# Two steps of each attention unit moved from behind a projection group to its middle, on TensorE

## The chip, the cores and the metric
The kernel runs on one core of one Trainium2 chip. The metric is the device time of one execution in microseconds (us), as the median of several runs. Five engines work side by side and meet at semaphores: TensorE (PE; its weight loads are PEld), VectorE (DVE), ScalarE (ACT), GpSimd (POOL) and the queue of DMA issues (SP).

## The reference
A decoder trunk of two layers on 1024 prompt tokens and 32 sample tokens, 1024 wide. What matters here is one layer, cut to its core:

```python
def branch_inputs(x, g_norm, w_in, pos):
    z = rmsnorm(x, g_norm) @ w_in
    q, k, v, ga, bg, cg, hc, gc = jnp.split(z, SPLITS, axis=-1)
    q = rope(q.reshape(b, t, N_HEADS, HEAD_DIM), pos)
    ...
    return q, k, v, ga, bg, cg * hc, gc

def attn_prompt(q, k, v, sink):          # blocks of 128 queries, window 128
    ...
    s = jnp.einsum('bnqhgd,bnkhd->bnhgqk', qb, kk, preferred_element_type=jnp.float32) * SCALE
    s = jnp.where(valid[None, :, None, None], s, NEG)
    p = sink_softmax(s, sink...)
    o = jnp.einsum('bnhgqk,bnkhd->bnqhgd', p.astype(vv.dtype), vv)

def branch_output(x, o_attn, ga, bg, conv_out, gc, w_out, p_i, w_pg, w_pp):
    mix = jnp.concatenate([o_attn * jax.nn.silu(ga), bg * conv_out * jax.nn.silu(gc)], axis=-1)
    x = x + mix @ w_out
    return x + jax.nn.sigmoid(x @ w_pg) * (p_i @ w_pp)
```

## The kernel before
Tokens lie along the free dimension in three chunks of 352, and float32 products are made of three matmuls with split weights and split activations. The input projection of a layer runs in 78 slots (26 weight tiles of 128 columns, three chunks each); a slot is one group of 24 matmuls of 128x352 into one of four PSUM banks, which VectorE then evicts. The attention of the prompt is cut into 16 units (8 blocks of 128 queries, 2 key heads), which start 2 or 3 slots apart from slot 26 on; a unit puts its scores on TensorE at its slot 0, the transposes of its probabilities at slot 4 and its values product at slot 6, all of them behind that slot's group. In between, VectorE and ScalarE make the softmax, and GpSimd masks the transposed probabilities. Each engine runs its instructions in program order; VectorE evicts a slot's group before it takes the scores of a unit of the same slot, and it takes the low part of the transposed probabilities out of PSUM before TensorE may write the next unit's there. Slots of the kind `hc` carry the convolution on VectorE behind their eviction.

Of the kernel before, what the change touches and what calls it, by code (L numbers as in the profile page):

```python
# [34 lines left out]
def hybrid_trunk(nc, x_prompt, x_sample, cache_k, cache_v, state_conv, p_prompt, p_sample, g_norm, w_in,  # L35
# [8 lines left out]
    KT = D // P  # L44
# [46 lines left out]
    def decode_at(slot, d):  # L91

        return [g for g in range(2) if D0 + 3 * g + d == slot]
# [41 lines left out]
    with ExitStack() as ctx:  # L135
# [134 lines left out]
        def cols(c):  # L270
            return slice(c * CH, (c + 1) * CH)
# [157 lines left out]

        @block.tensor  # L430
        def _(pe):
            def group(g, w, x, tiles, cs, waits=None, last=None):

                out = ring[:, g % 4, 0:CH]
                if g >= 4:
                    pe.wait_ge(free[g % 4], g // 4)
                n = len(tiles)
                for i, (kw, kx) in enumerate(tiles):
                    if waits:
                        pe.wait_ge(*waits(i))  # L440
                    for wp, xp in ((0, 0), (0, 1), (1, 0)):
                        mm = nc.tensor.matmul(out, ws[:, w % 2, wp, kw, :], x[:, xp, kx, cs],  # L442
                                              start=(i == 0 and wp == 0 and xp == 0), stop=(i == n - 1 and wp == 1))
                mm.then_inc(group_done, 1)
# [143 lines left out]
            for l in range(DEPTH):  # L588
                xa, mx = act[l % 2], act[1 - l % 2]
                m = 1 - l % 2  # L590
                g0 = l * GROUPS
                for f in range(NA):
                    w = l * FT + f
                    for c in range(NCH):
                        s = NCH * f + c
                        if l == 0 and f == 0:

                            for b in range(3 * c + 3 if c else 0, min(3 * c + 6, NB + 1)):
                                turn_x(b)
                            pe.wait_ge(S["x_lo"], 3 * c + 3)  # L600
                        pe.wait_ge(w_lo, w + 1)
                        waits = None
                        if l and f == 0:

                            waits = lambda i, c=c: (S["out_split"], (l - 1) * B_SLOTS + NCH * i + c + 1)
                        group(g0 + s, w, xa, [(k, k) for k in range(KT)], cols(c), waits)
                        if s == 0 and l:
                            norm_sums(l * NSQ)
                        if s == BCAST[min(l, 1)]:
                            broadcast(l)  # L610
                        if s == KC_TURN:
                            pe.wait_ge(S["kc_in"], 16 * (l + 1))
                            pe.wait_ge(S["rb_done"], 3 * (l + 1))
                            for b in range(DB):
                                mm = nc.tensor.transpose(pS[:, b * P:(b + 1) * P], kside[:, b, :], ident[:])
                            mm.then_inc(S["kc_turned"], 1)
                        if s == SC_TURN:
                            pe.wait_ge(S["sc_in"], 16 * (l + 1))
                            for j in range(4):
                                mm = nc.tensor.transpose(pO[:, j * 2 * DB:(j + 1) * 2 * DB], comb[0:2 * DB, j, :],  # L620
                                                         ident[0:2 * DB, 0:2 * DB])
                            mm.then_inc(S["sc_turned"], 1)
                        if s == V_TURN:
                            for g in range(g0 + 15, g0 + 18):
                                pe.wait_ge(free[g % 4], uses(g % 4, g + 1))
                            pe.wait_ge(S["kc_taken"], l + 1)
                            pe.wait_ge(S["sc_taken"], l + 1)
                            for b in range(NB):
                                nc.tensor.transpose(pS[:, b * P:(b + 1) * P], vraw[:, b * P:(b + 1) * P], ident[:])
                            mm = nc.tensor.transpose(pO[0:NS, 0:P], vraw[:, SEQ:T], ident[:])  # L630
                            mm.then_inc(S["v_turned"], 1)
                        for g in decode_at(s, 4):
                            decode_pv(l, g)
                        for u in at_slot(s, pv=6):
                            pv(l, u)
                        for g in decode_at(s, 3):
                            decode_turn(l, g)
                        for u in at_slot(s, turn=4):
                            turn(l, u)
                        for g in decode_at(s, 1):  # L640
                            decode_scores(l, g)
                        for u in at_slot(s, scores=0):
                            scores(l, u)
                        if s == D0:
                            decode_cache(l)
                        if s == TAILS:

                            pe.wait_ge(S["tail_ready"], 4 * (l + 1))
                            pe.wait_ge(S["scores_taken"], (2 * NB + 2) * (l + 1))
                            for j in range(4):  # L650
                                nc.tensor.transpose(pS[0:2 + NS, j * P:(j + 1) * P], utail[:, j, :], ident[:])
                            nc.tensor.transpose(pS[:, 512:512 + P], kT[:, SEQ - P:SEQ], ident[:])
                            mm = nc.tensor.transpose(pS[0:NS, 640:640 + P], kT[:, SEQ:T], ident[:])
                            mm.then_inc(S["tail_turned"], 1)

                g0 += A_SLOTS
                for f in range(KT):
                    w = l * FT + NA + f
                    pe.wait_ge(w_lo, w + 1)
                    for c in range(NCH):  # L660
                        waits = None
                        if f == 0:
                            waits = lambda i, c=c: (S["mix_split"], l * B_SLOTS + NCH * i + c + 1)
                        group(g0 + NCH * f + c, w, mx, [(k, k) for k in (4, 5, 6, 7, 0, 1, 2, 3)], cols(c), waits)
                        if c == 0 and f in P_TURNS:

                            i = P_TURNS.index(f)
                            pe.wait_ge(S["p_in"], 16 * (3 * l + i + 1))
                            if i == 0:
                                pe.wait_ge(S["tail_taken"], 3 * (l + 1))  # L670
                            else:
                                pe.wait_ge(S["p_hi"], 3 * l + i)
                                pe.wait_ge(S["p_lo"], 3 * l + i)
                            for k in range(KP):
                                for b in range(4 if i < 2 else 1):
                                    n = P if i < 2 else NS
                                    mm = nc.tensor.transpose(pS[:, k * 512 + b * P:k * 512 + b * P + n],
                                                             pn[0:n, b, k * P:(k + 1) * P], ident[0:n, 0:n])
                            mm.then_inc(S["p_turned2"], 1)

                g0 += B_SLOTS
                for f in range(KT):
                    w = l * FT + NA + KT + f
                    pe.wait_ge(w_lo, w + 1)
                    for c in range(NCH):
                        s = NCH * f + c
                        if s == 0:
                            pe.wait_ge(S["p_hi"], 3 * (l + 1))
                            pe.wait_ge(S["p_lo"], 3 * (l + 1))
                        group(g0 + 2 * s, w, pT, [(KT + k, k) for k in range(KP)], cols(c))  # L690
                        waits = None
                        if f == 0:
                            waits = lambda i, c=c: (S["mid_split"], l * B_SLOTS + NCH * i + c + 1)
                        group(g0 + 2 * s + 1, w, xa, [(k, k) for k in range(KT)], cols(c), waits)
                        if l == DEPTH - 1 and s == B_SLOTS - 2:
                            last_sums(0)
                            turn_y(0)
                            pe.wait_ge(S["mean_done"], DEPTH + 1)
                            turn_y(1)
# [672 lines left out]
```

## Time and profile before

| | before |
|---|---|
| median of 3 runs | 1164.19 us (1162.62 to 1164.29) |
| profiled execution | 1162.91 us, its span 1161.0 us |
| PE busy | 1138.4 us (98%) |
| DVE / ACT / POOL busy | 678.6 / 488.4 / 481.1 us |
| granted TensorE clock | 1.00 |
| PE's longest named waits | 12.4 us for the first input, 2.7 us for GpSimd's masks |

The busy time of an engine leaves out its waits. In a timeline, each row is a run of like instructions: start, duration, engine, line, operation, tiles and shapes, count, and in brackets the idle time before it and what ended that.

### The profile page before, as it was taken

The numbers are of one execution on the slowest core, as the hardware profiler recorded it, in microseconds if no ns is written. First come the engines' busy times: TensorE is split into PE (matmuls) and PEld (weight loads), VectorE is DVE, ScalarE is ACT, GpSimd is POOL, SyncE is SP. The second block draws the span as 40 slices with busy tenths as digits, with TensorE's granted clock in tenths as the row PEclk, the third lists the DMA queues.
The fourth block names the chain that finished last, engine by engine and source line by source line (L and its number), as shares of the span: only waits on it lengthen the run. The fifth ranks groups of instructions, "written<-read, shape, count | busy, mean of one in ns | idle before, by whom it ended". The sixth has DMA issues, their size and how long they took to land.

```text
span 1161.0 us, 18804 instructions
## 1 busy us (share of the span) xinstructions
PE 1138.4 (98%) x7288; PEld 1122.2 (97%) x7288; DVE 678.6 (58%) x1262; ACT 488.4 (42%) x1097; POOL 481.1 (41%) x655
## 2 busy tenths in 40 slices
PE   5999999999999999999999999999999999999997
PEld 5999999999999999999999999999999999999997
DVE  2453868787854444466634476878785544444444
ACT  5311556666553222333321146575755322233334
POOL 3634445656562323222434434465656423222220
PEclk9999999999999999999999999999999999999999
DMA  8632110111122211111063211111111211211103
GB/s 211 183 91 56 38 52 21 37 38 37 38 55 62 63 49 46 56 49 50 21 183 89 78 38 37 38 37 38 37 38 37 62 55 57 64 46 46 46 2 150
DMA packets 127953, 70.44 MB, mean 61 GB/s; under 512 B 43157, under 2 KB 123861, under 8 KB 127833
## 3 DMA queue, kind: packets, MB, share of 16 engines
q1 hardware_dynamic: 122400, 61.33, 18.6%
q10 hardware_dynamic: 5464, 7.92, 2.8%
q8 instruction: 58, 0.95, 0.3%
q14 instruction: 31, 0.25, 0.1%
HBM read 59.10 MB, written 6.76 MB: 57 GB/s over the span
## 4 chain that ended last, share of the span: by engine, by line
PE 83%; DVE 8%; ACT 5%; issue 2%; DMA 1%; POOL 1%; ACTq 0%; DVEq 0%
PE ring L442 76%; PE aux L480 1%; PE aux L456 1%; DVE yc L1238 1%; DMA xnat<-in_x_prompt_dram 1%; DVE st L1111 1%; ACT comb L794 1%; ACT ptcp L794 1%; PE aux L465 1%; DVE qst L1139 1%; DVE st L1115 1%; DVE kst L1142 1%; DVE ptcp L1109 1%; ACT ptcp L867 1%; DVE yc L1236 1%
## 5 line engine op out<-in xcount | busy, mean ns | idle before, releaser
L442 PE MATMUL ring<-act,ws 128*128 128x352 f32 x6048 | 993.6, 322 | 0.6 <-DVE kT L1183 0.3
L442 PEld LDWEIGHTS ring<-act,ws 128*128 128x128 f32 x6048 | 965.1, 188 | 2.7 <-DVE act L1013 0.5
L425 POOL TENSOR_TENSOR ws<-stage,ws 128x256 fp32r<-128x256 f32 x352 | 277.6, 820 | 535.2 <-ACT ws L726 535.2
L735 ACT ACTIVATE act<-tmp 128x352 fp32r<-128x352 f32 x120 | 59.7, 497 | 233.8 <-DVE tmp L1274 143.7
L419 POOL TENSOR_TENSOR stage<-stage,gT 128x256 f32<-128x256 f32 x208 | 133.6, 672 | 23.0 <-DMA stage<-in_w_in_dram 12.2
L726 ACT ACTIVATE ws<-stage 128x1024 fp32r<-128x1024 f32 (+1 forms) x84 | 91.5, 1090 | 94.1 <-PE ring L442 78.1
L1006 DVE TENSOR_TENSOR act<-tmp,act 128x352 fp32r<-128x352 f32 x120 | 70.4, 586 | 52.9 <-ACT act L735 52.1
L1300 DVE TENSOR_TENSOR tmp<-ring,gate 128x352 f32<-128x352 f32 x48 | 25.2, 524 | 83.5 <-ACT gate L942 83.5
L398 POOL TENSOR_SCALAR_AFFINE_SELECT pw<-pw 128x512 fp32r<-128x512 f32 x56 | 37.3, 669 | 79.7 <-ACT pw L872 75.3
L1272 DVE TENSOR_TENSOR tmp<-ring,act 128x352 f32<-128x352 f32 x48 | 25.2, 525 | 66.9 <-PE ring L442 66.9
L442 PE MATMUL ring<-pT,ws 128*128 128x352 f32 x288 | 53.7, 322 | 0.0
L942 ACT ACTIVATE gate<-ring 128x352 f32<-128x352 f32 x48 | 22.3, 465 | 62.5 <-PE ring L442 62.5
L442 PEld LDWEIGHTS ring<-pT,ws 128*128 128x128 f32 x288 | 47.2, 188 | 0.0
L856 ACT ACTIVATE gate<-gate 128x352 f32<-128x352 f32 x48 | 23.8, 496 | 51.5 <-DVE gate L1190 27.1
L794 ACT ACTIVATE comb<-comb,st 128x128 f32<-128x128 f32 x64 | 25.0, 391 | 46.1 <-DVE st L1115 46.1
L794 ACT ACTIVATE ptcp<-ptcp,st 128x128 f32<-128x128 f32 x64 | 25.0, 391 | 40.6 <-DVE st L1115 40.6
L1238 DVE SCALAR_TENSOR_TENSOR yc<-up,cwT,yc 128x352 f32<-128x352 f32 (+1 forms) x48 | 36.6, 762 | 1.7
L1183 DVE TENSOR_TENSOR raw<-ring,rb 128x352 f32<-128x352 f32 x24 | 12.5, 522 | 41.6 <-PE ring L442 41.6
L456 PE MATMUL aux<-kst,qst 128*128 128x256 f32 (+1 forms) x256 | 35.9, 283 | 0.0
L401 POOL TENSOR_SCALAR_AFFINE_SELECT pw<-pw 128x1024 fp32r<-128x1024 f32 x28 | 33.9, 1212 | 1.9
L456 PEld LDWEIGHTS aux<-kst,qst 128*128 128x128 f32 x256 | 33.5, 190 | 0.0
L1139 DVE TENSOR_TENSOR qst<-raw,qst 64x512 fp32r<-64x512 f32 x32 | 25.9, 810 | 12.0 <-ACT kst L807 11.3
(191 smaller groups left out, 998.0 us busy)
## 6 DMA issues: line engine op xcount, KB each, us to landing
stage<-in_w_in_dram SPq DMA_DIRECT2D x36, 512.0 KB, 3.8
stage<-in_w_in_dram SPq DMA_DIRECT2D x32, 256.0 KB, 3.8
stage<-in_w_pg_dram SPq DMA_DIRECT2D x16, 512.0 KB, 3.7
rot<-raw ACTq DMA_DIRECT2D x32, 132.0 KB, 2.4
stage<-in_w_out_dram SPq DMA_DIRECT2D x32, 128.0 KB, 2.9
stage<-in_w_out_dram SPq DMA_DIRECT2D x16, 256.0 KB, 3.1
out_dram<-xnat SPq DMA_DIRECT2D x6, 512.0 KB, 3.2
xnat<-in_x_prompt_dram SPq DMA_DIRECT2D x4, 512.0 KB, 7.7
```

Of the source, the lines that this page charges most:

```text
L398: pool.affine_select(out=halves[:, 0, own], in_=halves[:, 1, own], fill=0.0, base=0, pattern=[[0, 4], [1, P]], **cur).then_inc(S["masked"], 1)
L401: pool.affine_select(out=halves[:, 1], in_=halves[:, 1], fill=0.0, base=0, pattern=[[0, 8], [-1, P]], **prev).then_inc(S["masked"], 1)
L419: scaled = nc.gpsimd.tensor_tensor(part, part, gT[:, l, k:k + 2].rearrange("p (k a) -> p k a", a=1) .to_broadcast([P, 2, P]), ALU.mult)
L425: rest = nc.gpsimd.tensor_tensor(ws[:, s, 1, k:k + 2, :], stage[:, s, k:k + 2, :], ws[:, s, 0, k:k + 2, :].bitcast(F32), ALU.subtract)
L442: mm = nc.tensor.matmul(out, ws[:, w % 2, wp, kw, :], x[:, xp, kx, cs], start=(i == 0 and wp == 0 and xp == 0), stop=(i == n - 1 and wp == 1))
L456: mm = nc.tensor.matmul(pS4[:, t, keys], qst[:, g, t, :], kst[:, g, part, keys], start=(part == 0), stop=(part == 1))
L726: nc.scalar.activation(ws[:, w % 2, 0, 0:n, :], stage[:, w % 2, 0:n, :], ACT.Copy).then_inc(w_hi, 1)
L735: nc.scalar.activation(dst, tmp[:, s % 2, :], ACT.Copy).then_inc(S["hi_out"], 1)
L794: nc.scalar.activation(cb[:, t, :], cb[:, t, :], ACT.Exp, bias=st[:, 1, t:t + 1], scale=SCALE, accum_out=st[:, 4, t:t + 1]).then_inc(S["ex ...
L1006: V.tensor_tensor(dst, tmp[:, s % 2, :], hi.bitcast(F32), ALU.subtract).then_inc(done, 1)
L1139: V.tensor_tensor(qst[other, gg, :, :], raw[m][own, :, tok], qst[own, gg, :, :].bitcast(F32), ALU.subtract).then_inc(S["qk_lo"], 1)
L1238: link(V.scalar_tensor_tensor(ytmp[:, c, 0:n], up[:, c * CH + i:c * CH + i + n], w3[i], ytmp[:, c, 0:n], ALU.mult, ALU.add))
```

## The change
A group takes a function that it calls after half of its tiles, 12 of 24 matmuls. In the input projection that function holds the transposes of the decode and prompt units (`decode_turn`, `turn`) and the prompt units' scores (`scores`) of the slot; the values products and all else stay behind the group. The other engines' programs are as they were.

```diff
-            def group(g, w, x, tiles, cs, waits=None, last=None):
+            def group(g, w, x, tiles, cs, waits=None, halfway=None):
...
                 for i, (kw, kx) in enumerate(tiles):
+                    if halfway and 2 * i == n:
+                        halfway()
                     if waits:
                         pe.wait_ge(*waits(i))
...
-                        group(g0 + s, w, xa, [(k, k) for k in range(KT)], cols(c), waits)
+
+                        def units():
+
+                            for g in decode_at(s, 3):
+                                decode_turn(l, g)
+                            for u in at_slot(s, turn=4):
+                                turn(l, u)
+                            for u in at_slot(s, scores=0):
+                                scores(l, u)
+
+                        group(g0 + s, w, xa, [(k, k) for k in range(KT)], cols(c), waits, units)
...
                         for u in at_slot(s, pv=6):
                             pv(l, u)
-                        for g in decode_at(s, 3):
-                            decode_turn(l, g)
-                        for u in at_slot(s, turn=4):
-                            turn(l, u)
                         for g in decode_at(s, 1):
                             decode_scores(l, g)
-                        for u in at_slot(s, scores=0):
-                            scores(l, u)
```

## Rows read from the trace of the kernel before

**Rows 1.** Busy time by stretch: the attention units of layer 0 and of layer 1.
```profile
core 0: us, PE busy (x) PEld busy (x) DVE busy (x) ACT busy (x) POOL busy (x), PEclk, DMA share, GB/s
...
130.00:330.00 200.00, 198.59 (x1276) 193.53 (x1275) 155.19 (x324) 128.47 (x351) 112.51 (x148) 1.00 0.14 38
...
700.00:890.00 190.00, 188.57 (x1211) 183.59 (x1209) 146.09 (x296) 121.64 (x339) 111.23 (x146) 1.00 0.14 37
```

**Rows 2.** Timeline of PE, from the scores of slot 45 to the values product of slot 51.
```profile
228.19 1.11 PE L456 MATMUL aux<-kst,qst 128*128 128x256 f32 x8
...
252.85 3.98 PE L442 MATMUL ring<-act,ws 128*128 128x352 f32 x24
256.67 0.87 PE L480 MATMUL aux<-pw,vsb 128*128 128x512 f32 x2
258.48 0.73 PE L480 MATMUL aux<-pw,vsa 128*128 128x512 f32 x2 [0.94 <-POOL pw L401]
```

**Rows 3.** Timeline of DVE: the eviction of slot 45, and the low part in slot 50.
```profile
228.38 0.53 DVE L1188 TENSOR_TENSOR tmp<-ring,rb 128x352 f32<-128x352 f32 x1 [0.60 <-PE ring L442]
...
255.36 0.69 DVE L1150 TENSOR_TENSOR pw<-aux,pw 128x512 fp32r<-128x512 f32 x1
```

## The prediction
> TensorE bounds the kernel where the change acts: it is busy for 198.59 of 200 us and 188.57 of 190 us in the stretches of the attention units, at the full granted clock [rows 1]. The change removes no matmul, so only its idle time can move: 1.41 + 1.43 = 2.84 us by these rows, somewhat more in truth, since the modelled end of a matmul hides part of a wait. The worst wait is the values product of slot 51, which begins at 256.67 us but whose second pair starts only at 258.48 us, released by a GpSimd mask [rows 2].
>
> That mask is late because VectorE's work for the scores and convolutions of slots 45 to 47 piles up. The pile begins with the eviction at 228.38 us, which TensorE's group released after 0.60 us of idleness [rows 3]. Today the 1.11 us of scores come behind that group [rows 2]; afterwards they lie inside it, so the group ends, and the pile starts, about 0.9 us later. Nor does the moved transpose start freely: the middle of the group at 252.85 us is about 254.8 us, but VectorE takes the low part out of that PSUM bank until 255.36 + 0.69 = 256.05 us [rows 2, 3]. TensorE would stop there for about 1.2 us, 2 us with the later pile, instead of at the values product, which then finds its masks made.
>
> I expect the wait to change its place and to grow by 0.5 to 0.9 us in each of three such piles per layer, six in all: 3 to 5 us, less some 0.5 us of smaller waits that the transposes, now ahead of the values product, cover. The sum is 1164.2 + 3.3 = 1167.5 us.
>
> The strongest way to the other side: scores and transposes half a group earlier let ScalarE copy sooner, the masks come in time, and the idle 2.84 us and its hidden part vanish, which ends at about 1160.5 us.
>
> Predicted 1167.5 us, range 1162.5 to 1171; faster 0.16, within 0.2% 0.33, slower 0.51.

## The result and the profile after

The change made the kernel slower: 1170.18 us (median of 6 runs, 1167.94 to 1170.51) against 1164.24 us (6 runs, 1162.62 to 1165.24), a ratio of 1.0052 with a 95% interval of 1.0042 to 1.0062. The profiled execution took 1169.87 us, its span 1167.9 us, 6.9 us more than the span before.

Line numbers of the kernel after are 2 to 6 higher: L444 is the projection's matmul, L458 the scores, L467 the transposes, L482 the values product; on VectorE, L1194 is the eviction of an `hc` slot and L1156 the low part.

Busy time by stretch of the kernel after, which answers to [rows 1]; the columns are those of [rows 1]:

```profile
130.00:330.00 200.00, 195.50 (x1257) 191.13 (x1256) 153.45 (x322) 126.11 (x350) 110.30 (x146) 1.00 0.14 38
700.00:890.00 190.00, 185.44 (x1195) 181.29 (x1194) 145.30 (x298) 118.84 (x336) 107.20 (x142) 1.00 0.14 37
```

TensorE's idle time in these stretches is 4.50 + 4.56 = 9.06 us, up from 2.84 us. The waits of TensorE in the kernel after (line waited at, releaser: total us, times, longest):

```profile
PE aux L585 <- DMA xnat<-in_x_prompt_dram: 12.0, 2, 7.2
PE aux L467 <- DVE pw L1156: 8.9, 9, 1.5
```

No values product waits any more; nine transposes do, each until VectorE has taken the low part of the unit before (the rest that the split of its probabilities leaves over) out of the PSUM bank that they write. The timeline of PE in the kernel after, which answers to [rows 2]:

```profile
227.83 1.11 PE L458 MATMUL aux<-kst,qst 128*128 128x256 f32 x8
...
252.56 3.98 PE L444 MATMUL ring<-act,ws 128*128 128x352 f32 x24
258.02 0.63 PE L467 MATMUL aux<-ident,ptcp 128*128 128x128 f32 x4 [1.49 <-DVE pw L1156]
...
260.42 0.63 PE L482 MATMUL aux<-pw,vsb 128*128 128x512 f32 x2
260.88 0.62 PE L482 MATMUL aux<-pw,vsa 128*128 128x512 f32 x2
```

The timeline of DVE in the kernel after, which answers to [rows 3]:

```profile
230.89 0.52 DVE L1194 TENSOR_TENSOR tmp<-ring,rb 128x352 f32<-128x352 f32 x1 [2.07 <-PE ring L444]
...
257.19 0.69 DVE L1156 TENSOR_TENSOR pw<-aux,pw 128x512 fp32r<-128x512 f32 x1
```

Two rows of TensorE in the trace of before, a group and what follows it without a wait:

```profile
171.12 3.98 PE L442 MATMUL ring<-act,ws 128*128 128x352 f32 x24
174.94 0.63 PE L480 MATMUL aux<-pw,vsa 128*128 128x512 f32 x2
```

How to read them together: 24 projection matmuls without a wait behind them take 3.82 us from start to start (171.12 to 174.94 us), so the transposes were due at 252.56 + 3.82 = 256.38 us. They began at 258.02 us, 1.64 us late, of which the bracket shows 1.49. VectorE had waited 2.07 us, instead of 0.60 us, for the group that starts its pile (the long run of work behind that eviction) at 230.89 us. From that eviction to the end of the low part (257.19 + 0.69) pass 26.99 us.

Counted like this, the late starts of layer 0 stand in slots 39, 44, 51, 56 and 63; 39, 51 and 63 lie behind the three piles, which begin in slots 33, 45 and 57. Before they were 0.65, 0.32, 1.46, 0 and 0.31 us, at the values products, 2.74 us in all; after, 1.64, 0.87, 1.64, 0.32 and 0.84 us, at the transposes, 5.31 us.

Not all of the 6.9 us lies there. From the first unit's transposes to the last unit's, TensorE has the same work in every kernel of this study:

| | layer 0, from, to: us | layer 1, from, to: us | both, against before |
|---|---|---|---|
| before | 156.35, 329.67: 173.32 | 716.22, 889.62: 173.40 | |
| after | 154.37, 330.52: 176.15 | 718.46, 894.67: 176.21 | +5.64 us |

The rows of these transposes, first of before, then of the kernel after:

```profile
156.35 0.60 PE L465 MATMUL aux<-ident,comb 128*128 128x128 f32 x4
...
329.67 0.60 PE L465 MATMUL aux<-ident,ptcp 128*128 128x128 f32 x4
...
716.22 0.60 PE L465 MATMUL aux<-ident,comb 128*128 128x128 f32 x4
...
889.62 0.60 PE L465 MATMUL aux<-ident,ptcp 128*128 128x128 f32 x4
```

```profile
154.37 0.60 PE L467 MATMUL aux<-ident,comb 128*128 128x128 f32 x4
...
330.52 0.60 PE L467 MATMUL aux<-ident,ptcp 128*128 128x128 f32 x4
...
718.46 0.60 PE L467 MATMUL aux<-ident,comb 128*128 128x128 f32 x4
...
894.67 0.60 PE L467 MATMUL aux<-ident,ptcp 128*128 128x128 f32 x4
```

The rest of the span's difference, about 1.3 us, goes with a drop of the granted clock between the two layers, which is told of in the last section.

### The profile page after: what moved, and what is told of

The parts are those of the page before. It is cut to its first block, busy times and chain, and to the rows that moved or that the text cites. A ratio compares the mean times of both kernels' runs of the same rounds, so it can differ in the third digit from the quotient of the medians.

```text
span 1167.9 us, 18804 instructions
## 1 busy us (share of the span) xinstructions
PE 1139.7 (98%) x7288; PEld 1125.0 (96%) x7288; DVE 676.2 (58%) x1262; ACT 487.6 (42%) x1097; POOL 479.5 (41%) x655
## 4 chain that ended last, share of the span: by engine, by line
PE 76%; DVE 12%; ACT 7%; issue 3%; DMA 1%; ACTq 0%; DVEq 0%
PE ring L444 70%; DVE yc L1244 2%; DVE st L1117 1%; ACT comb L800 1%; ACT ptcp L800 1%; PE aux L458 1%; DMA xnat<-in_x_prompt_dram 1%; DVE qst L1145 1%; PE aux L482 1%; DVE kst L1148 1%; ACT ptcp L873 1%; DVE yc L1242 1%; DVE st L1121 1%; DVE up L1240 1%; DVE ptcp L1115 1%
## 5 line engine op out<-in xcount | busy, mean ns | idle before, releaser
L444 PE MATMUL ring<-act,ws 128*128 128x352 f32 x6048 | 998.1, 323 | 0.6 <-DVE kT L1189 0.3
L444 PEld LDWEIGHTS ring<-act,ws 128*128 128x128 f32 x6048 | 967.7, 188 | 4.3 <-DVE act L1019 0.6
L444 PE MATMUL ring<-pT,ws 128*128 128x352 f32 x288 | 53.8, 322 | 0.0
L444 PEld LDWEIGHTS ring<-pT,ws 128*128 128x128 f32 x288 | 47.2, 188 | 0.0
L458 PE MATMUL aux<-kst,qst 128*128 128x256 f32 (+1 forms) x256 | 35.9, 283 | 0.0
L458 PEld LDWEIGHTS aux<-kst,qst 128*128 128x128 f32 x256 | 33.4, 190 | 0.0
L1280 DVE TENSOR_TENSOR tmp<-tmp,act 128x352 f32<-128x352 f32 x48 | 30.0, 626 | 1.6
```

Source lines behind the costliest of these rows:

```text
L458: mm = nc.tensor.matmul(pS4[:, t, keys], qst[:, g, t, :], kst[:, g, part, keys], start=(part == 0), stop=(part == 1))
L1280: V.tensor_tensor(t, t, xa[:, 1, f, cols(c)].bitcast(F32), ALU.add).then_inc(S["sum_ready"], 1)
```

## The experiments

Four kernels ran on one chip, beside 26 runs of the kernel before with a median of 1163.19 us (1161.93 to 1165.0). Each is shown as an edit of the kernel after. The stretches are measured as above.

| in the middle of the group | median us | ratio to before, 95% interval | stretches of layer 0 and 1, us | against before |
|---|---|---|---|---|
| transposes | 1164.11 (11 runs) | 1.0012, 1.0003 to 1.0021 | 173.86, 173.85 | +0.99 us |
| scores, 12 of 16 units | 1166.39 (8 runs) | 1.0028, 1.0017 to 1.0038 | 174.73, 174.75 | +2.76 us |
| scores of `hc` slots, 6 of 16 | 1166.40 (7 runs) | 1.0027, 1.0016 to 1.0037 | 174.82, 174.79 | +2.89 us |
| transposes, scores but for `hc` slots | 1164.54 (11 runs) | 1.0012, 1.0003 to 1.0021 | 173.95, 174.02 | +1.25 us |
| all of it (the change) | 1170.18 (6 runs, beside its own runs of before) | 1.0052, 1.0042 to 1.0062 | 176.15, 176.21 | +5.64 us |

### Only the transposes in the middle (turns_mid)

```diff
                             for u in at_slot(s, turn=4):
                                 turn(l, u)
-                            for u in at_slot(s, scores=0):
-                                scores(l, u)
...
                         for g in decode_at(s, 1):
                             decode_scores(l, g)
+                        for u in at_slot(s, scores=0):
+                            scores(l, u)
```

> Only the transposes (decode and prompt) stand in the middle of the group; all scores are behind it again. Theory 1 (the scores inside the group delay its end, so VectorE's pile of convolutions and softmax starts later and hands its results over later): the pile starts as before, so only the transposes' earlier demand for their PSUM bank counts. From the low parts' ends in the trace of before (196.79, 221.43, 256.05, 280.14, 313.81 us) and the middles of the groups (196.30, 220.77, 254.77, 280.01, 313.67 us), with 0.14 us of latency, the waits come to 3.4 us a layer against 2.74 us before: about +1.3 us in all, 1165 to 1166.5 us, the long waits standing at the transposes. Theory 2 (the early demand of the transposes is itself the main cost): nearly the whole loss, 1168 to 1170.5 us. Theory 3 (each cut of a group costs time on TensorE): half of it, about 1167 us, without waits that account for it.

It took 1164.11 us, a ratio of 1.0012: 0.9 us above the median of before on this chip, where 1.3 us was expected; the range that was named, 1165 to 1166.5 us, was reckoned from the earlier median of before, 1164.2 us. TensorE's wait in this kernel, by the list of waits:

```profile
PE aux L467 <- DVE pw L1156: 4.8, 8, 0.9
```

Its timeline of DVE, the pile's first eviction and the low part, and then its timeline of PE, the group ahead of the late transposes:

```profile
229.36 0.52 DVE L1194 TENSOR_TENSOR tmp<-ring,rb 128x352 f32<-128x352 f32 x1 [1.16 <-PE ring L444]
...
255.79 0.69 DVE L1156 TENSOR_TENSOR pw<-aux,pw 128x512 fp32r<-128x512 f32 x1
```

```profile
253.88 2.07 PE L444 MATMUL ring<-act,ws 128*128 128x352 f32 x12
256.63 0.63 PE L467 MATMUL aux<-ident,ptcp 128*128 128x128 f32 x4 [0.68 <-DVE pw L1156]
```

The waits do stand at the transposes, but they are short. Here 12 matmuls are due to end 1.91 us (half of 3.82) after 253.88 us, so the transposes are due 255.79 - 229.36 = 26.43 us after the pile's start; the pile needs 255.79 + 0.69 - 229.36 = 27.12 us and they come 0.84 us late. Theory 2, by which the early demand alone would cost most of the loss, falls. So does theory 3: the sixteen cut groups of layer 0 add 173.86 - 173.32 = 0.54 us, and the late starts (1.02, 0.85, 0.84, 0.31 and 0.02 us in slots 39, 44, 51, 56 and 63, 3.04 us against 2.74) account for 0.30 of it; 0.24 us is left for the cuts.

### Only scores in the middle (scores_mid)

```diff
-                            for g in decode_at(s, 3):
-                                decode_turn(l, g)
-                            for u in at_slot(s, turn=4):
-                                turn(l, u)
-                            for u in at_slot(s, scores=0):
+                            for u in at_slot(s, scores=0) if not at_slot(s, turn=4) + decode_at(s, 3) else ():
                                 scores(l, u)
...
                             pv(l, u)
+                        for g in decode_at(s, 3):
+                            decode_turn(l, g)
+                        for u in at_slot(s, turn=4):
+                            turn(l, u)
                         for g in decode_at(s, 1):
                             decode_scores(l, g)
+                        for u in at_slot(s, scores=0) if at_slot(s, turn=4) + decode_at(s, 3) else ():
+                            scores(l, u)
```

> Only scores stand in the middle of the group, 12 of the 16 units of a layer, all those in hc slots among them (the scores of the four slots that also hold a transpose stay behind it); the transposes are behind the values products again. Theory 1: the pile starts 0.9 us later, no transpose waits, and the waits stand at the values products again, longer than before: about +1.9 us a layer, 1167 to 1169 us. Theory 2: 1164 to 1165 us. Theory 3: about 40% of the loss, 1166.5 us, without waits that account for it.

It took 1166.39 us, a ratio of 1.0028: 3.2 us above its runs of before, where twice 1.9 us was expected, so the direction and the place were right and the size a little high. The theory's range began at 1167 us, again reckoned from 1164.2 us. The waits of its TensorE are at the values products again:

```profile
PE aux L482 <- POOL pw L401: 4.5, 6, 1.0
...
PE aux L482 <- POOL pw L398: 0.5, 2, 0.2
```

### Only the scores that share a slot with a convolution (scores_hc_mid)

```diff
-                            for g in decode_at(s, 3):
-                                decode_turn(l, g)
-                            for u in at_slot(s, turn=4):
-                                turn(l, u)
-                            for u in at_slot(s, scores=0):
+                            for u in at_slot(s, scores=0) if A_TILES[f][0] == "hc" else ():
                                 scores(l, u)
...
                             pv(l, u)
+                        for g in decode_at(s, 3):
+                            decode_turn(l, g)
+                        for u in at_slot(s, turn=4):
+                            turn(l, u)
                         for g in decode_at(s, 1):
                             decode_scores(l, g)
+                        for u in at_slot(s, scores=0) if A_TILES[f][0] != "hc" else ():
+                            scores(l, u)
```

> Only the 6 of 16 units a layer whose scores share a slot with a convolution (hc) have them in the middle of the group; the other scores and all transposes are as before. Theory 1: these are the groups that start VectorE's piles, so the loss is that of all scores in the middle, 1167 to 1169 us, with the waits at the values products. Theory 1b (any group end that comes later delays VectorE): 6 of 16 of it, about 1165.5 us. Theory 2: 1164 us. Theory 3: 1165 to 1165.5 us.

It took 1166.40 us, a ratio of 1.0027: 6 of the 16 units cost what 12 cost in the run above. That the others add nothing sets theory 1 apart from theory 1b, by which it would have been 1.3 us above before instead of 3.2; theory 1's 1167 us is missed as a time, by the same lower median of before. In this kernel and the next, VectorE's line numbers are 2 higher than in the kernel after. Its timeline of DVE, the pile's first eviction and the low part, and its timeline of PE at the values product:

```profile
230.20 0.52 DVE L1196 TENSOR_TENSOR tmp<-ring,rb 128x352 f32<-128x352 f32 x1 [1.53 <-PE ring L444]
...
256.50 0.69 DVE L1158 TENSOR_TENSOR pw<-aux,pw 128x512 fp32r<-128x512 f32 x1
```

```profile
257.54 0.40 PE L482 MATMUL aux<-pw,vsb 128*128 128x512 f32 x1
258.17 0.49 PE L482 MATMUL aux<-pw,vsb 128*128 128x512 f32 x1 [0.23 <-POOL pw L398]
259.61 0.73 PE L482 MATMUL aux<-pw,vsa 128*128 128x512 f32 x2 [0.95 <-POOL pw L401]
```

VectorE idles for 1.53 us before the pile, 0.93 us more than in [rows 3]. The last pair of the product starts 2.07 us after the first matmul, against 1.81 us in [rows 2]. The growth is smaller than the delay because the pile itself was shorter: it took 256.50 + 0.69 - 230.20 = 26.99 us here and 27.67 us before (228.38 to 256.05 us): 0.93 later, 0.68 shorter, 0.25 us left.

### The change without the scores of those slots (all_but_hc_scores)

```diff
-                            for u in at_slot(s, scores=0):
+                            for u in at_slot(s, scores=0) if A_TILES[f][0] != "hc" else ():
                                 scores(l, u)
...
                         for g in decode_at(s, 1):
                             decode_scores(l, g)
+                        for u in at_slot(s, scores=0) if A_TILES[f][0] == "hc" else ():
+                            scores(l, u)
```

> The change, but the scores of the 6 units a layer whose slot holds a convolution (hc) stay behind the group; transposes and the other 10 units' scores are in its middle. Theory 1: the piles start as before, so it costs what the transposes alone in the middle cost, 1165 to 1166.5 us, and the low parts end as early relative to the groups as before. Theory 1b: 10 of 16 of the scores' share on top, about 1168 us. Theory 2: 1168 to 1170.5 us. Theory 3: about 80% of the loss, 1169 us.

It took 1164.54 us, a ratio of 1.0012, the same as the transposes alone; the median lies half a microsecond under the range that was named, which was reckoned from a median of before that is 1 us higher. Its wait of TensorE:

```profile
PE aux L467 <- DVE pw L1158: 4.7, 8, 0.9
```

The transposes that bound its stretch of layer 0:

```profile
155.06 0.60 PE L467 MATMUL aux<-ident,comb 128*128 128x128 f32 x4
...
329.01 0.60 PE L467 MATMUL aux<-ident,ptcp 128*128 128x128 f32 x4
```

So with everything else of the change in place, putting six of sixteen score steps a layer back behind their groups takes away 5.64 - 1.25 = 4.39 of the 5.64 us.

## Why the prediction was right, and which term was too small

The main cause: the scores of an attention unit now lie inside a projection group, so that group ends later, and VectorE, which evicts the group before it takes those scores, starts a long run of work (a pile) later. Six of the 16 units of a layer have their scores in a slot that also carries a convolution on VectorE; there, three piles a layer begin that have no slack. VectorE's only waits in the pile of slots 45 to 50 are 0.45 and 1.32 us, for ScalarE, which itself worked without a break from the moment VectorE's softmax step let it go. Rows of VectorE in the kernel after:

```profile
239.95 0.69 DVE L1156 TENSOR_TENSOR pw<-aux,pw 128x512 fp32r<-128x512 f32 x1 [0.45 <-ACT pw L878]
...
253.43 0.69 DVE L1165 TENSOR_TENSOR raw<-aux,ptcp 64x512 f32<-64x512 f32 x1 [1.32 <-ACT ptcp L873]
```

In layer 0, the chain from the eviction in slot 45 to the low part in slot 50 (what the split of a unit's transposed probabilities leaves over, which VectorE takes out of PSUM) takes 26.99 us in the kernel after, 27.12 us with the transposes alone in the middle, and 26.99 us with those slots' scores alone. The next unit's transposes, now asked for in the middle of their group, come due 26.43 us after that eviction with the scores behind the group, and 256.38 - 230.89 = 25.49 us with the scores inside it. The difference, 0.94 us, is TensorE's time for the scores. TensorE's transposes start late by what is missing and some 0.15 us from the end of the low part to their start: 0.84 and 1.64 us. Of 5.64 us that the whole change costs in the two stretches of attention units, 4.39 us went away when only the scores of the convolution slots were put back behind their groups (ratio to before 1.0012 instead of 1.0052). Alone, these scores cost 2.89 us and the transposes 0.99 us, so the scores are the larger part either way; 1.76 us come only when all is moved together, and the 4.39 us count them all to the scores. By slot the same is seen: against the kernel with only the transposes in the middle, whose transposes come 1.02, 0.85, 0.84, 0.31 and 0.02 us late in slots 39, 44, 51, 56 and 63 of layer 0, the scores inside the groups add 0.62, 0.80 and 0.82 us behind the three piles (39, 51 and 63) and 0.02 and 0.01 us in the other two.

**TensorE sets the end there, and only its idle time can move: right.** With all of its work unchanged, TensorE's idle time in the two stretches of the units rose from 2.84 to 9.06 us. Cutting a group in two costs next to nothing: with only the sixteen units' transposes in the middle, the stretch of layer 0 grew by 0.54 us, and 0.30 us of that are waits.

**The wait leaves the values product and goes to the transposes: right.** Before, the values product waited up to 0.94 us for a GpSimd mask. After, no values product waits, and nine transposes wait 8.9 us in all for the unit before's low part to leave their PSUM bank. The place was foretold from the trace of before, the size too high: a stop of 1.2 us that grows to 2 us in slot 51, where 0.84 us with the transposes alone in the middle and 1.64 us with the whole change were measured. The prediction took the pile at its length of before, 27.67 us; it was 0.55 and 0.68 us shorter. TensorE could not go round the stop: nothing behind the transposes started before them. The Trainium skill says so in PSUM — Partial Sum Buffer, Engine vs sequencer instructions: matmuls start and complete in program order. The trace agrees: the second half of the group stood still for 1.49 us behind transposes that wait for another engine.

**Each pile of VectorE starts about 0.9 us later: right.** VectorE's idle time before the first eviction of the pile of slot 45 was 1.16 us with the transposes alone in the middle and 2.07 us with the scores inside the group too, 0.91 us more. With the transposes behind the group it was 0.60 us before and 1.53 us when only the convolution slots' scores were in the middle, 0.93 us more.

**The sum, 3.3 us: right in its direction, too small.** The median moved by 5.9 us, inside the range of 1162.5 to 1171 us but near its upper end. The sum had a growth of 3 to 5 us for six piles, taken as 3.8 us, less a gain of 0.5 us for small waits that the transposes would cover by standing ahead of the values product. The term that was mis-sized is the one for the transposes. Alone in the middle they cost 0.99 us (ratio 1.0012), because they wait for the low part in places where the values product hardly did: in slot 44, 0.87 us after against 0.32 before, and in slot 56, 0.32 us against none. That is 0.87 us in layer 0 that no pile explains, about 1.7 us in both layers (an estimate: layer 1's stretch grew by 2.81 us, layer 0's by 2.83). The growth behind the piles came out within its bounds, in part by luck: it was to be 0.5 to 0.9 us each and was 0.99, 0.18 and 0.53 us in slots 39, 51 and 63, about 3.4 us in both layers by the same estimate. The remaining 0.5 us in both layers is time that the late starts don't account for, most likely the cuts.

**What the sum left out: the two parts cost more together.** 0.99 us of the transposes and 2.89 us of those scores make 3.88 us, and the change costs 5.64 us. The reason is that the length of a pile changes with the moment at which it starts. From the eviction to the end of the low part, in layer 0:

| pile from slot | before | transposes alone | those scores alone | the whole change |
|---|---|---|---|---|
| 33 | 26.43 us | 26.79 us | 26.37 us | 26.52 us |
| 45 | 27.67 us | 27.12 us | 26.99 us | 26.99 us |
| 57 | 26.53 us | 26.30 us | 25.88 us | 26.15 us |

In the piles of slots 45 and 57 each part alone got back some of its cost (0.55 and 0.68 us, 0.23 and 0.65 us), and together they got back 0.68 and 0.38 us, not the sums; the pile of slot 33 went the other way by 0.21 us. These differences add up to 0.84 us, where 2.83 - 0.54 - 1.50 = 0.79 us of layer 0's growth were to be explained. Why a pile is shorter at one moment than at another is shown only for one of its steps, in the last section.

**The way to the other side, that everything would come half a group earlier: wrong for this kernel.** ScalarE did copy sooner: it waits for TensorE's scores in slot 45, and it had them earlier. But VectorE came to the copy only behind the eviction and the convolution, and these came later. Rows of ScalarE before, then after:

```profile
229.33 0.60 ACT L876 ACTIVATE comb<-aux 128x512 f32<-128x512 f32 x1 [2.05 <-PE aux L456]
235.00 0.40 ACT L794 ACTIVATE comb<-comb,st 128x128 f32<-128x128 f32 x1 [5.07 <-DVE st L1115]
```

```profile
228.98 0.60 ACT L882 ACTIVATE comb<-aux 128x512 f32<-128x512 f32 x1 [0.67 <-PE aux L458]
236.85 0.40 ACT L800 ACTIVATE comb<-comb,st 128x128 f32<-128x128 f32 x1 [7.27 <-DVE st L1121]
```

What ScalarE won, it spent waiting for VectorE's softmax step, 7.27 instead of 5.07 us.

## What to carry to other kernels

Work put into the middle of an accumulation group does not only come earlier; it makes the group end later by its own time, and with it everything that begins with the group's eviction. Before moving a step forward, look at the engine that receives it: if that engine does the eviction first and then has a chain without slack, the earlier operand buys nothing and the later eviction is paid. And look at what the moved step waits for: half a group earlier, a buffer that used to be free in time may still be held. The costs of two moves need not add up: here 0.99 and 2.89 us alone were 5.64 us together.

## What the runs showed of the hardware

**The same VectorE operation took 0.53 or 1.05 us.** The product of two SBUF tiles (128x352, float32) in slot 45 took 1.05 us in the kernel before and 0.53 us with the transposes alone in the middle:

```profile
228.94 1.05 DVE L1234 TENSOR_TENSOR up<-tmp,yc 128x352 f32<-128x352 f32 x1
```

```profile
229.92 0.53 DVE L1240 TENSOR_TENSOR up<-tmp,yc 128x352 f32<-128x352 f32 x1
```

In the trace of before it started at 228.94 us, 0.06 us after a GpSimd subtraction on SBUF had started (228.88 us, four passes in 3.49 us); in the other kernel 0.62 us after one. In both it ended about 0.4 us after that pass of GpSimd: at 230.00 us behind a pass that ended at 229.62 us, and at 230.45 us behind one that ended at 230.04 us. With the whole change it took 0.98 us and ended 0.39 us after a pass, so the change did not move it clear of GpSimd. The first slot of that pile, from one eviction to the next, took 6.51 us before, 5.97 us with the transposes alone and 5.84 us with the whole change, there by shorter steps behind the product. The Trainium skill, SBUF — State Buffer, Who interferes with whom, describes a port pair for which VectorE with two SBUF inputs and a GpSimd operation that reads SBUF contend, so that the second of them waits for the first; the ends of the product, 0.38 to 0.41 us after GpSimd's pass however early it started, agree with that.

**TensorE's clock fell to its lower level in some executions.** Busy time by stretch of the kernel after, around the start of layer 1 (the third number from the end is the granted clock):

```profile
592.00:593.00 1.00, 1.00 (x5) 1.00 (x5) 0.86 (x5) 0.00 (x0) 0.30 (x1) 0.50 1.42 464
593.00:594.00 1.00, 1.00 (x5) 1.00 (x5) 1.00 (x1) 0.00 (x0) 0.00 (x0) 0.50 1.28 488
594.00:595.00 1.00, 1.00 (x5) 1.00 (x4) 0.13 (x1) 0.00 (x0) 0.00 (x0) 0.50 0.63 142
```

At a granted clock of 0.50, 1.2 instead of 2.4 GHz, 5 projection matmuls begin in a microsecond; with the transposes alone in the middle it stayed at 1.00 there and 8 or 9 began. Ahead of the fall TensorE had run 18 matmuls of 128x1 in 2.17 us (from 589.15 us). The same 18 stand in every kernel. Of the six profiled executions the clock fell at that place in two, that of the change and that with the convolution slots' scores alone, and not in that of before; between the units of layer 0 and those of layer 1 it cost 387.94 - 386.55 = 1.39 us in the profiled pair. What decides it is not shown, nor whether the change makes it more frequent. All six runs of the change show a mean clock of 0.997 to 0.999, the 26 of before 0.997 to 1.0. Compared at 0.999, the one such run of the change took 1167.94 us and those of before 1161.9 to 1163.7 us; at 0.997, four of the change took 1169.87 to 1170.51 us and five of before 1164.6 to 1165.0 us. At either clock it is at least 4 us more, so the loss does not hang on the clock.
